# A hybrid encoder layer on one core: last rows stored unsummed, first feed-forward step reordered, last two down groups in eight banks, head pairs sharing state matmuls

## The chip, the cores and the metric

The kernel runs on one core of one Trainium2 chip. The metric is the device time of one execution in microseconds. Before the change it is 2442.91 us, the median of three runs (2440.92, 2442.91, 2445.68).

The engines that the text speaks of are TensorE (PE in the profile: matmuls, with their weight loads as PEld), VectorE (DVE), ScalarE (ACT), GpSimd (POOL), and SyncE (SP), whose queue here only issues DMAs.

## What is computed

One layer, for 2048 new positions of one stream and 64 of a second, running stream; model width 1024, feed-forward width 2816:

```
def mixer(xn, conv_prev, gla_prev, ...):
    z = xn @ w_in
    bg, cg, h, q, k, v, gr, r = jnp.split(z, SPLITS, axis=-1)
    cv, conv_new = causal_dwconv(cg * h, conv_prev, conv_w)
    y_conv = rmsnorm(bg * cv, g_conv)
    logg = log_sigmoid(gr @ w_alpha + b_alpha) / 16
    o, gla_new = gla(q, k, v, logg, gla_prev)      # 4 heads, chunks of 64
    y_gla = rmsnorm(o, g_gla) * silu(r)
    return concat([y_conv, y_gla]) @ w_out, conv_new, gla_new

def step(s, inp):                                  # inside gla, per chunk
    d, dsn = inp
    return d[..., None] * s + dsn, s
...
o = o_intra + jnp.einsum('nbhik,nbhkv->nbhiv', qt, s_start)

def conv_ffn(xn, prev, w_up, conv_w, w_down):
    u = xn @ w_up
    uc, new = causal_dwconv(u, prev, conv_w)       # width 3
    a, g = jnp.split(uc, 2, axis=-1)
    return (jax.nn.silu(g) * a) @ w_down, new

x = x + mixer(rmsnorm(x, norm1));  x = x + conv_ffn(rmsnorm(x, norm2));  y = rmsnorm(x, final_norm)
```

The outputs are y for both streams, the last two rows of each convolution's input, and the state of the four heads. Everything is float32.

## The kernel before

**Precision.** Nearly every product is done with split operands: an operand is a high part in a fast 32-bit matmul format (ScalarE's Copy makes it) and a low part, the rest (VectorE or GpSimd subtracts). A product is three matmuls: high by high, low by high, high by low (`product`, L1374 to L1376). The small matmuls of the attention group are plain float32.

**Blocks.** The positions are cut in three blocks of 768, 768 and 580 columns (512, a gap of 2, the 64 of the second stream, 2 of padding). First a mixer phase runs over the three blocks (0 to about 955 us of the span). Each position tile of 128 gets its attention outputs in `outputs_1` and `outputs_2`: per head, state (64 rows of a head, two heads stacked to 128 partitions) times the scaled queries, four matmuls of 64 columns each, accumulated in one PSUM bank (L1494, L1501). Queries of the other head of a pair are zeros in `q_exp[:, pair, head, :]`. Then a feed-forward phase runs over the three blocks, each in 22 steps f of 128 hidden channels (twice 128 columns of `w_up`).

**The up product of a step.** Two halves of the contraction (1024) by two halves of a block's columns by the two parts of `w_up` (a and g) would be eight half products. The kernel does seven (`NP = 7`) by Winograd's form of Strassen's scheme: operand i of the weights (`wq`, from `wu_raw` or, for i = 1, 3, 4, 6, from sums `wu_sum` that VectorE makes in `sum_up`) by operand i of the activations (`xo[i]`). The activations' operands are prepared once per block: operands 0, 2, 6 are plain quarters, operands 4, 1, 3, 5 are sums of quarters (`combine`, L1925 to L1930). All are stored to a DRAM tensor `x_ops` (L701 plain, L712 sums) and loaded back a block at a time (L586) into `xo_raw`; ScalarE makes the high part (`high_x`, L994), VectorE or GpSimd the low part (`low_x`, L1726 or L880). Product i of the block's first step waits for its own operand. VectorE combines the seven results (`r_1`, `r_2` L2051, `r_3` L2063, `put` L2015, L2081), then come the convolution taps (L1996), SiLU (ScalarE, L1026), the gate product (L2005), the hidden operand's high part (ScalarE, L1042) and low part (GpSimd, L891).

**The kept operands.** In block 0, ScalarE and GpSimd split all seven weight operands of each step; the four that are sums are stored to DRAM (`w_ops`, L576) and in blocks 1 and 2 loaded back (L582). ScalarE may overwrite a kept operand in `wq` for step 1 only when its store of step 0 has landed (`op_stored`, in `high_up`, L982).

**Down products.** A step's 12 (block 2: 10) down groups, one for each row tile and half of 1024 columns, run over the next two steps. They rotate through four PSUM banks (4 to 7), and VectorE adds each into `resid` (L1979; for the 64-row tile also L1984) before its bank is used again. After the last step come: the 10 groups of step 20, the first four of step 21, eight transposes of the convolutions' last rows, the other six; with them the final norm by tiles (`final_rstd` on ScalarE, L941 to L945; `final_scale` on VectorE, L1704; store L599). `y_n` has two slots, so the square of tile t waits for the store of tile t - 2.

**What sets the order.** Each engine's program is written out by hand, with counting semaphores between the engines. An engine executes its own in order, so that a waiting instruction holds everything behind it, and SP's DMA issues are in that order too. The places that the change touches are: the end of the mixer phase and step (0, 0) of the feed-forward phase (block 0, step 0); the step (1, 21), in which block 2's operands are prepared; and the end.

At the first place SP's program reads

```
for i, half, c0 in ((0, 0, 0), (2, 1, 0), (6, 1, c)):          # L701: x_ops of block 2, plain
    sp.dma_start(x_ops[b, i, :, :, 0:c], stash(b, half)[:, :, c0:c0 + c])...
if b == NB - 1: sp.wait_ge(wu_lo, splits(0, 0, 5)); load_up(0, 1)
sp.wait_ge(x_sums, sums_before(b + 1))                         # both combine calls done
if b == NB - 1:
    sp.wait_ge(ops_stored, 16 * 3 * NB)
    for i in range(5, NP): load_x_op(0, i)
for i, n in X_SUM.items(): sp.dma_start(x_ops[b, i, :, :, 0:c], tst[:, n, :, 0:c])...   # L712
...
sp.wait_ge(sums_stored, 16 * 4 * NB); load_down(0)             # then the store_op's of step 0
```

The stash of block 2 (`xs_last`, `xs_b`) lies where operands 5 and 6 of block 0 go, so those two are loaded only after it is stored.

## Time and profile before

| | us |
|---|---|
| median of three runs | 2442.91 |
| the profiled execution, its own time | 2440.73 |
| its span in the trace | 2439.0 |
| PE busy | 2329.7 (96%) |
| DVE busy | 1602.0 (66%) |
| POOL busy | 1161.3 (48%) |
| ACT busy | 974.4 (40%) |
| granted TensorE clock, mean | 0.989 of full |

All positions in time below are microseconds from the span's start. 1.7 us of the profiled execution's time lie outside the span. A row of the timeline gives the start, the time, the engine, the line, the operation with output and inputs, a count where several equal ones were merged, and in square brackets the idle time of the engine just before and what released it. Lines are those of the kernel before. A matmul's record overlaps the next one's, so its pace is read from the distance of two starts.

### The profile page before, as it was taken

Reading aid. Unit: us, or ns where it says so; the run is one execution under the profiler, and the core shown is the slowest. Engines: PE = TensorE matmul, PEld = TensorE weight load, DVE = VectorE, ACT = ScalarE, POOL = GpSimd, SP = SyncE. Lnnn points to the kernel's source line nnn. Section 1 sums busy time; section 2 is a strip of 40 time slices with the busy share of each in tenths; the row PEclk is TensorE's granted clock in tenths of the full one; section 3 lists DMA queues with packets and bytes.
Section 4 is the critical chain, followed back from the end, with each engine's and each line's share of the span. In section 5 each row is a group of like instructions: output and inputs, shape, how many; then the busy total and the mean of one; then the engine's idle time right before and its main releaser. Section 6 shows DMA issues by size and latency. Waiting matters only on the chain. (4 is left out here: it accounts for less than half of the span.)

```text
span 2439.0 us, 39246 instructions
## 1 busy us (share of the span) xinstructions
PE 2329.7 (96%) x13090; PEld 2127.6 (87%) x13090; DVE 1602.0 (66%) x2415; ACT 974.4 (40%) x1879; POOL 1161.3 (48%) x1125
## 2 busy tenths in 40 slices
PE   7999999999999998599999999999999998999996
PEld 6899878899788986599999998899999997999995
DVE  2046671155650667599889888676676677878787
ACT  4333353333453434344444445433333345344443
POOL 3222323222523336687787786444444454555552
PEclk9999999999999999799999999999999999999998
DMA  5111335111452233744444446644444466555552
GB/s 163 52 52 44 121 113 177 44 52 44 143 187 76 72 121 133 270 175 155 167 160 155 169 158 248 240 142 150 156 142 151 154 211 233 194 193 198 193 196 78
DMA packets 260718, 358.59 MB, mean 147 GB/s; under 512 B 12284, under 2 KB 198481, under 8 KB 260625
## 3 DMA queue, kind: packets, MB, share of 16 engines
...
HBM read 278.32 MB, written 78.97 MB: 146 GB/s over the span
## 5 line engine op out<-in xcount | busy, mean ns | idle before, releaser
L1374 PE MATMUL ps<-xo,wq 128*128 128x384 f32 (+1 forms) x1848 | 599.7, 325 | 41.7 <-DVE xo L1726 17.1
L1375 PE MATMUL ps<-xo,wq 128*128 128x384 f32 (+1 forms) x1848 | 598.6, 324 | 0.0
L1376 PE MATMUL ps<-xo,wq 128*128 128x384 f32 (+1 forms) x1848 | 598.3, 324 | 0.0
L1979 DVE TENSOR_TENSOR resid<-resid,ps 128x512 f32<-128x512 f32 (+1 forms) x748 | 489.9, 680 | 74.7 <-PE ps L1376 46.1
L471 POOL TENSOR_TENSOR w_lo<-raw,w_hi 128x512 fp32r<-128x512 f32 x192 | 251.1, 1334 | 575.4 <-ACT w_hi L464 575.4
L872 POOL TENSOR_TENSOR wq<-wu_raw,wq 128x256 fp32r<-128x256 f32 x396 | 384.7, 995 | 94.1 <-ACT wq L982 94.1
L1374 PEld LDWEIGHTS ps<-xo,wq 128*128 128x128 f32 x1848 | 350.6, 190 | 63.3 <-issue 36.4
L1375 PEld LDWEIGHTS ps<-xo,wq 128*128 128x128 f32 x1848 | 351.2, 190 | 20.3
L1376 PEld LDWEIGHTS ps<-xo,wq 128*128 128x128 f32 x1848 | 351.2, 190 | 0.0
L1374 PE MATMUL ps<-xt_hi,w_hi 128*128 128x384 f32 (+4 forms) x960 | 316.5, 330 | 6.4 <-DVE xt_lo L1718 3.3
L1996 DVE SCALAR_TENSOR_TENSOR up_y<-up_u,params,up_y 128x768 f32<-128x768 f32 (+1 forms) x264 | 287.2, 1088 | 49.5 <-ACT up_y L1018 30.8
L1375 PE MATMUL ps<-xt_hi,w_lo 128*128 128x384 f32 (+4 forms) x960 | 309.9, 323 | 0.0
L1376 PE MATMUL ps<-xt_lo,w_hi 128*128 128x384 f32 (+4 forms) x960 | 309.8, 323 | 0.0
L1374 PE MATMUL ps<-wd_hi,hid_hi 128*128 128x512 f32 x704 | 276.3, 393 | 11.9 <-DVE resid L1979 11.4
L1376 PE MATMUL ps<-wd_lo,hid_hi 128*128 128x512 f32 x704 | 277.4, 394 | 0.0
L1375 PE MATMUL ps<-wd_hi,hid_lo 128*128 128x512 f32 x704 | 274.6, 390 | 0.0
L897 POOL TENSOR_TENSOR wd_lo<-wd_raw,wd_hi 128x512 fp32r<-128x512 f32 x132 | 173.1, 1333 | 154.9 <-ACT wd_hi L1049 154.9
L891 POOL TENSOR_TENSOR hid_lo<-up_y,hid_hi 128x384 fp32r<-128x384 f32 (+1 forms) x132 | 120.5, 935 | 166.1 <-ACT hid_hi L1042 166.1
L1374 PEld LDWEIGHTS ps<-xt_hi,w_hi 128*128 128x128 f32 x960 | 182.0, 190 | 18.5 <-issue 8.4
L872 POOL TENSOR_TENSOR wq<-wu_sum,wq 128x256 fp32r<-128x256 f32 x176 | 161.6, 944 | 71.8 <-ACT wq L982 70.6
L1375 PEld LDWEIGHTS ps<-xt_hi,w_lo 128*128 128x128 f32 x960 | 182.1, 190 | 5.5 <-issue 0.5
L1376 PEld LDWEIGHTS ps<-xt_lo,w_hi 128*128 128x128 f32 x960 | 181.8, 189 | 5.0
...
## 6 DMA issues: line engine op xcount, KB each, us to landing
...
```

The costliest lines, as they stand in the source:

```text
L471: last = pool.tensor_tensor(w_lo[:, s, r], raw[:, s, r], w_hi[:, s, r].bitcast(F32), ALU.subtract)
L872: last = pool.tensor_tensor(wq[:, WQ_AT[i], 1, r], src[:, r], wq[:, WQ_AT[i], 0, r].bitcast(F32), ALU.subtract)
L891: last = pool.tensor_tensor(hid_lo[:, par, r], up_y[:, 0, r], hid_hi[:, par, r].bitcast(F32), ALU.subtract)
L897: last = pool.tensor_tensor(wd_lo[:, par, r], wd_raw[:, r], wd_hi[:, par, r].bitcast(F32), ALU.subtract)
L1374: pe.matmul(out, lh, rh, start=(first and n == 0), stop=False, skip_group_check=skip)
L1375: pe.matmul(out, ll, rh, start=False, stop=False, skip_group_check=skip)
L1376: last = pe.matmul(out, lh, rl, start=False, stop=end, skip_group_check=skip)
L1979: last = dve.tensor_tensor(resid[0:m, t, s], resid[0:m, t, s], ps[0:m, bank, :], ALU.add)
L1996: dve.scalar_tensor_tensor(y, up_u[:, m, tap:tap + w], params[:, FFN_TAP + tap, bass.ds(m * NF + f, 1)], y, ALU.mult, ALU.add).then_inc(su ...
```

## The change

It has four parts.

- **Last rows stored unsummed.** `combine` is no longer called for block 2. Its fourth plain quarter is stored instead of the four sums, and the sums are made on VectorE in step (1, 21) from the quarters loaded back (`sum_late`, four subtractions of 128 x 1160 elements, two inputs from SBUF each; two of the quarters lie in a new tile `x_late`).
- **First feed-forward step reordered.** In block 0 the low parts of operands 2 and 4 move from GpSimd to VectorE. ScalarE makes the high parts of operands 5 and 6 before it splits step 1's weights, VectorE makes `sum_up` of step 1 after their low parts. SP waits for the four plain stores, loads operands 5 and 6, then the weights of step 1, `w_down`, then stores the kept operands. VectorE now waits for the four stores ahead of `r_3`.
- **Last two steps' down groups in eight banks.** A group's matmuls of step 20 and of step 21 accumulate in the same bank (`FINAL_BANKS`), so VectorE adds each group once. The 64-row tile comes first (`FINAL_ORDER`) and is done with three matmuls a step. The transposes move to the end of PE's program, and their copies from VectorE to ScalarE. In `finish_up` of the last step the tap product is ahead of `keep_rows`.
- **Head pairs.** `outputs_1` and `outputs_2` do two matmuls with an output of 2 x 64 columns in place of four of 64.

`wu_raw` and `wu_sum` also change their places, and the slots in them.

```diff
 NP = 7
-S1, S2, S3, S4 = 0, 1, 2, 3
-A_RAW = {0: 0, 2: 1, 5: 3}
+S3, S4, S1, S2 = 0, 1, 2, 3
+A11, A12, A21, A22 = 2, 3, 0, 1
+A_RAW = {0: A11, 2: A12, 5: A22}
 A_SUM = {1: S2, 3: S3, 4: S1, 6: S4}
+SUM_ORDER = [S1, S2, S3, S4]
...
+LATE_B12, LATE_B22 = 1, 6
+LATE_ORDER = [4, 1, 3, 5]
 HEAD_SHARE = {12: [0, 0, 0, 0, 1, 2, 2], 10: [0, 0, 0, 0, 1, 1, 2]}
 TAIL_SHARE = {12: [2, 2, 2, 1, 0, 0, 0], 10: [2, 2, 1, 1, 0, 0, 0]}
+FINAL_ORDER = [4, 0, 1, 2, 3]
+FINAL_BANKS = [4, 5, 6, 7, 0, 3, 1, 2, 4, 5]
+TAIL_BANKS = [6, 7]
 LAST_HEAD_SHARE = [0, 0, 0, 2, 2, 2, 2]
...
-                for i, half, c0 in ((0, 0, 0), (2, 1, 0), (6, 1, c)):
+                if b == NB - 1:
+                    sp.wait_ge(gap_zero, 8)
+                for i, half, c0 in [(0, 0, 0), (2, 1, 0), (6, 1, c)] + [(LATE_B12, 0, c)] * (b == NB - 1):
                     sp.dma_start(x_ops[b, i, :, :, 0:c], stash(b, half)[:, :, c0:c0 + c]).then_inc(ops_stored, 16)
-                if b == NB - 1:
+                if b < NB - 1:
+                    sp.wait_ge(x_sums, sums_before(b + 1))
+                    for i, n in X_SUM.items():
+                        sp.dma_start(x_ops[b, i, :, :, 0:c], tst[:, n, :, 0:c]).then_inc(sums_stored, 16)
+                else:
+                    sp.wait_ge(ops_stored, 16 * (3 * NB + 1))
+                    for i in range(5, NP):
+                        load_x_op(0, i)
                     sp.wait_ge(wu_lo, splits(0, 0, 5))
                     load_up(0, 1)
-                sp.wait_ge(x_sums, sums_before(b + 1))
-                if b == NB - 1:
-                    sp.wait_ge(ops_stored, 16 * 3 * NB)
-                    for i in range(5, NP):
-                        load_x_op(0, i)
-                for i, n in X_SUM.items():
-                    sp.dma_start(x_ops[b, i, :, :, 0:c], tst[:, n, :, 0:c]).then_inc(sums_stored, 16)
-                if b == NB - 1:
                     second[b].wait(sp, "turned", 2 * nt)
-                    sp.wait_ge(sums_stored, 16 * 4 * NB)
                     load_down(0)
...
-                act.wait_ge(xo_loaded[i], 16 * (b + 1))
                 v = [t[:, XO_AT[i], n, :].rearrange("p (k c) -> p k c", k=4)[:, :, 0:c] for t, n in ((xo, 0), (xo_raw, 1))]
+                if b < NB - 1 or i in (0, 2):
+                    act.wait_ge(xo_loaded[i], 16 * (b + 1))
+                elif i in X_SUM:
+                    act.wait_ge(x_late_sums, LATE_ORDER.index(i) + 1)
+                else:
+                    act.wait_ge(x_late_loaded, 32)
+                    act.wait_ge(up_done, NP * b * NF)
+                    v[1] = x_late[:, 1].rearrange("p (k c) -> p k c", k=4)
                 act.activation(v[0], v[1], ACT.Copy).then_inc(xo_high, 1)
...
+                at_end = b == NB - 1 and is_last(f)
+                if not at_end:
+                    keep_rows(b, f)
                 wait(act, h_lo, g)
                 taps_start(b, 0, f).then_inc(y_a, 1)
+                if at_end:
+                    keep_rows(b, f)
...
-                if edge == 0:
+                if edge == 0 and b:
...
-                if more:
+                if more and not first_of_all:
...
+                if first_of_all:
+                    high_x(b, 6)
+                    high_up(nb, nf, 0)
+                    high_up(nb, nf, 1)
...
-                    for h in range(HEADS):
-                        last = pe.matmul(ps[:, B_O, h * P:h * P + CHUNK], s[:, h // 2, :], q_exp[:, h // 2, h % 2, 0:CHUNK],
+                    for q in range(2):
+                        last = pe.matmul(two_heads(q)[:, :, 0:CHUNK], s[:, q, :], q_exp[:, q, :, 0:CHUNK],
...
-                    for h in range(HEADS):
-                        last = pe.matmul(ps[:, B_O, h * P + CHUNK:(h + 1) * P], gla_s[:, h // 2, :],
-                                         q_exp[:, h // 2, h % 2, CHUNK:P], start=False, stop=True, skip_group_check=True)
+                    for q in range(2):
+                        last = pe.matmul(two_heads(q)[:, :, CHUNK:P], gla_s[:, q, :],
+                                         q_exp[:, q, :, CHUNK:P], start=False, stop=True, skip_group_check=True)
                     mix.inc(last, "d2")
...
+            def final_groups(numbers, part):
+                for n in numbers:
+                    t, h = FINAL_ORDER[n // 2], n % 2
+                    c0, m = tile_cols(b, t)
+                    cols = slice(h * 512, (h + 1) * 512)
+                    rows_hi, rows_lo = ((hid_hi[:, part, c0:c0 + m], hid_lo[:, part, c0:c0 + m]) if m == P else
+                                        (hid_s[:, part, 0:DEC], hid_s[:, part, DEC:2 * DEC]))
+                    last = product(ps[0:m, FINAL_BANKS[n], :], [(rows_hi, rows_lo, wd_hi[:, part, cols], wd_lo[:, part, cols])],
+                                   first=part == 0, final=part == 1)
+                    if part:
+                        last.then_inc(down_done, 1)
+            summed = 4 + groups_before_final(b)
             down_ready(b, NF - 2)
-            for share in tail_shares(b, NF - 2):
-                down(b, NF - 2, 0, share)
+            pe.wait_ge(bank_free, summed)
+            final_groups(range(0, 4), 0)
+            pe.wait_ge(c11_read, NB * NF)
+            final_groups(range(4, 6), 0)
+            pe.wait_ge(c21_read, NB * NF)
+            final_groups(range(6, 7), 0)
+            pe.wait_ge(c12_read, NB * NF)
+            final_groups(range(7, 8), 0)
             down_ready(b, NF - 1)
-            down(b, NF - 1, 1, range(0, 4))
-            pe.wait_ge(y_a, NB * NF)
+            final_groups(range(0, 8), 1)
+            for n in (8, 9):
+                pe.wait_ge(bank_free, summed + n - 7)
+                for part in range(2):
+                    final_groups([n], part)
+            pe.wait_ge(h_hi, NB * NF)
+            pe.wait_ge(bank_free, summed + 4)
...
-                last = pe.transpose(ps[0:w, i // 4, (i % 4) * P:(i % 4 + 1) * P], src[:, i % 2, :], ident[:, :])
+                last = pe.transpose(ps[0:w, TAIL_BANKS[i // 4], (i % 4) * P:(i % 4 + 1) * P], src[:, i % 2, :], ident[:, :])
...
+            def sum_late(i):
+                c = HALF[NB - 1]
+                def raw_x(i):
+                    return xo_raw[:, XO_AT[i], 1, :].rearrange("p (k c) -> p k c", k=4)[:, :, 0:c]
+                b12, b22 = (x_late[:, n].rearrange("p (k c) -> p k c", k=4) for n in range(2))
+                left, right = {4: (b12, raw_x(0)), 1: (b22, raw_x(4)), 3: (b22, b12), 5: (raw_x(2), raw_x(1))}[i]
+                dve.wait_ge(up_done, NP * (NB - 1) * NF - NP + i + 1)
+                dve.wait_ge(x_late_loaded, 32)
+                if i == 4:
+                    dve.wait_ge(xo_loaded[0], 16 * NB)
+                if i == 1:
+                    dve.wait_ge(x_late_sums, 1)
+                if i == 5:
+                    dve.wait_ge(xo_loaded[2], 16 * NB)
+                    dve.wait_ge(x_late_sums, 2)
+                dve.tensor_tensor(raw_x(i), left, right, ALU.subtract).then_inc(x_late_sums, 1)
             def low_x(b, i):
+                if i not in LOW_BY_V[b]:
+                    return
                 c = HALF[b]
...
+                        low_x(0, 2)
                         n2.wait(dve, "scaled", nt)
                         sum_up(0, 1)
-                        n2.wait(dve, "hi", 2 * 3)
-                        done = combine(b, *PIECES[b][3][0], done)
                 if nxt:
...
-                    last_combine()
+                    low_x(b, 3)
+                    low_x(b, 4)
...
-                if b == 0 and not is_last(f):
+                first_of_all = b == 0 and edge == 0
+                if b == 0 and not is_last(f) and not first_of_all:
...
+                if first_of_all:
+                    dve.wait_ge(ops_stored, 16 * (3 * NB + 1))
...
+                if first_of_all:
+                    sum_up(g + 1, 0)
+                    sum_up(g + 1, 1)
+                if at_last and b + 1 == NB - 1:
+                    sum_late(4)
+                    sum_late(1)
+                    sum_late(3)
```

PE at the attention outputs of one tile. Before, four matmuls for the state in each of the two places:

```order
L1494 MATMUL ps<-q_exp,gla_s 128x64 x4
L1501 MATMUL ps<-q_exp,gla_s 128x64 x4
```

and now:

```order
L1558 MATMUL ps<-q_exp,gla_s 128x2x64 x2
L1565 MATMUL ps<-q_exp,gla_s 128x2x64 x2
```

Four matmuls become two with twice the columns.

ACT from its table load at the end of the mixer phase, before (`xo<-xo_raw` is a high part of an activation operand, here 3, 4, 5, 6 in that order; `wq` a weight operand's):

```order
574 L1279 ACT_TABLE_LOAD
575 L982 ACTIVATE wq<-wu_sum 128x512
576 L994 ACTIVATE xo<-xo_raw 128x1536
577 L982 ACTIVATE wq<-wu_sum 128x512
578 L982 ACTIVATE wq<-wu_raw 128x512
579 L982 ACTIVATE wq<-wu_sum 128x512
580 L994 ACTIVATE xo<-xo_raw 128x1536
581 L982 ACTIVATE wq<-wu_raw 128x512
582 L982 ACTIVATE wq<-wu_sum 128x512
583 L1312 ACTIVATE up_u<-ps 128x384
584 L994 ACTIVATE xo<-xo_raw 128x1536
```

and now, from the same table load:

```order
574 L1328 ACT_TABLE_LOAD
575 L1018 ACTIVATE wq<-wu_sum 128x512
576 L1038 ACTIVATE xo<-xo_raw 128x1536 x2
577 L1018 ACTIVATE wq<-wu_sum 128x512
578 L1018 ACTIVATE wq<-wu_raw 128x512
579 L1018 ACTIVATE wq<-wu_sum 128x512
580 L1362 ACTIVATE up_u<-ps 128x384
581 L1038 ACTIVATE xo<-xo_raw 128x1536 x2
582 L1018 ACTIVATE wq<-wu_raw 128x512
583 L1018 ACTIVATE wq<-wu_sum 128x512
```

Rows 581 and 582 before are step 1's weight operands 0 and 1, the second of which needs the store of step 0's; operands 5 and 6 (one row now) have moved ahead of both.

VectorE in step (1, 21), before (L1979 adds a down group, L1726 is a low part, for operand 0 and then 1 of block 2; L2081 frees a PSUM bank; L1996 are taps):

```order
796 L1979 TENSOR_TENSOR resid<-resid,ps 128x512
797 L1726 TENSOR_TENSOR xo<-xo_raw,xo 128x4x290
798 L2081 TENSOR_TENSOR up_u<-ps,r_65 128x384
799 L1979 TENSOR_TENSOR resid<-resid,ps 128x512 x2
800 L1726 TENSOR_TENSOR xo<-xo_raw,xo 128x4x290
801 L1996 SCALAR_TENSOR_TENSOR up_y<-up_u,params,up_y 128x768 x2
```

and now:

```order
789 L2089 TENSOR_TENSOR resid<-resid,ps 128x512
790 L1829 TENSOR_TENSOR xo_raw<-x_late,xo_raw 128x4x290 x2
791 L1829 TENSOR_TENSOR xo_raw<-x_late 128x4x290
792 L1839 TENSOR_TENSOR xo<-xo_raw,xo 128x4x290
793 L2198 TENSOR_TENSOR up_u<-ps,r_65 128x384
794 L2089 TENSOR_TENSOR resid<-resid,ps 128x512 x2
795 L1829 TENSOR_TENSOR xo_raw<-xo_raw 128x4x290
796 L1839 TENSOR_TENSOR xo<-xo_raw,xo 128x4x290
797 L2106 SCALAR_TENSOR_TENSOR up_y<-up_u,params,up_y 128x768 x2
```

Three late sums stand ahead of the bank's release, the fourth behind it.

## Rows read from the trace of the kernel before

**Rows 1.** The page, part 1: busy time and share of the span.

```profile
PE 2329.7 (96%) x13090; PEld 2127.6 (87%) x13090; DVE 1602.0 (66%) x2415; ACT 974.4 (40%) x1879; POOL 1161.3 (48%) x1125
```

**Rows 2.** Waits of PE, whole span: waited for; us in total, times, longest.

```profile
PE ps L1374 <- DVE xo L1726: 17.1, 1, 17.1
...
PE ps L1374 <- POOL xo L880: 7.4, 1, 7.4
```

**Rows 3.** Timeline of PE at the first feed-forward step.

```profile
1001.84 0.66 PE L1374 MATMUL ps<-xo,wq 128*128 128x384 f32 x1 [17.12 <-DVE xo L1726]
...
1017.46 0.41 PE L1374 MATMUL ps<-xo,wq 128*128 128x384 f32 x1 [2.23 <-DVE r L2051]
```

**Rows 4.** Timeline of ACT at the same place.

```profile
997.57 0.63 ACT L982 ACTIVATE wq<-wu_sum 128x512 fp32r<-128x512 f32 x1 [17.68 <-DMA w_ops<-wq]
...
998.47 1.47 ACT L994 ACTIVATE xo<-xo_raw 128x1536 fp32r<-128x1536 f32 x1
```

**Rows 5.** Timeline of SP's queue at the same place.

```profile
963.38 0.55 SPq L701 DMA_DIRECT2D x_ops<-xs_last  x1
...
978.13 5.75 SPq L712 DMA_DIRECT2D x_ops<-tst  x4
992.36 2.12 SPq L576 DMA_DIRECT2D w_ops<-wq  x3
```

**Rows 6.** Time to landing: line 701 in 955 to 975, then line 586 in 920 to 1010.

```profile
DMA to landing us min/median/max: 3.4/5.9/7.1
...
DMA to landing us min/median/max: 4.1/5.7/7.8
```

**Rows 7.** Timeline of DVE in the first step.

```profile
981.01 1.18 DVE L1736 TENSOR_TENSOR wu_sum<-wu_raw 128x512 f32<-128x512 f32 x1 [5.12 <-DMA wu_raw<-in_w_up_dram]
...
999.98 1.76 DVE L1726 TENSOR_TENSOR xo<-xo_raw,xo 128x1536 fp32r<-128x1536 f32 x1 [14.98 <-ACT xo L994]
```

**Rows 8.** Timeline of PE at the attention outputs of a tile.

```profile
831.94 1.05 PE L1487 MATMUL ps<-v_tok,k_end_t 128*128 128x128 f32 x8
832.83 1.06 PE L1491 MATMUL ps<-att,v_tok 128*128 128x128 f32 x8
833.72 1.00 PE L1494 MATMUL ps<-q_exp,gla_s 128*128 128x64 f32 x8
834.65 0.69 PE L1456 MATMUL ps<-w_al,gate_in 32*128 32x256 f32 x2
...
841.75 1.00 PE L1501 MATMUL ps<-q_exp,gla_s 128*128 128x64 f32 x8
842.58 0.66 PE L1462 MATMUL ps<-tri,lg 128*128 128x128 f32 x4
...
846.30 1.02 PE L1509 MATMUL ps<-o_sq,ones 128*128 128x512 f32 x2
```

**Rows 9.** Busy time by windows: PE, PEld, DVE, ACT, POOL; clock, DMA.

```profile
100.00:200.00 100.00, 98.98 (x560) 89.24 (x559) 41.03 (x95) 34.80 (x72) 25.29 (x20) 1.00 0.15 44
...
2000.00:2020.00 20.00, 18.23 (x109) 16.38 (x109) 19.47 (x27) 9.06 (x18) 17.23 (x17) 1.00 0.43 144
```

**Rows 10.** Timeline of DVE, then of POOL, in step (1, 21).

```profile
1994.50 1.50 DVE L1726 TENSOR_TENSOR xo<-xo_raw,xo 128x1160 fp32r<-128x1160 f32 x1 [0.83 <-ACT xo L994]
...
1993.48 3.69 POOL L897 TENSOR_TENSOR wd_lo<-wd_raw,wd_hi 128x512 fp32r<-128x512 f32 x2 [4.75 <-ACT wd_hi L1049]
```

**Rows 11.** Timelines at the end: PE, POOL, ACT, SP's queue.

```profile
2409.55 0.50 PE L1374 MATMUL ps<-wd_hi,hid_hi 128*128 128x512 f32 x1 [3.62 <-DVE resid L1979]
...
2410.04 1.43 POOL L891 TENSOR_TENSOR hid_lo<-up_y,hid_hi 128x256 fp32r<-128x256 f32 x2
...
2418.93 1.06 ACT L941 ACTIVATE y_n<-resid 128x1024 f32<-128x1024 f32 x1 [7.92 <-DVE resid L1979]
...
2432.29 1.88 SPq L781 DMA_DIRECT2D out_dram<-tails_out  x4
...
2435.57 0.53 SPq L599 DMA_DIRECT2D out_dram<-y_n  x1
```

146 lines of the change are left out of this document (85 added, 61 removed).

## The prediction

> **What bounds the kernel now.** I read the page's busy times first: PE is busy for 2329.7 of 2439.0 us, 96%, DVE 66%, POOL 48% [rows 1]. The reader is to see that only two things can shorten this kernel: less work on PE where PE is full, or fewer and shorter holes in PE's row. So the waits of PE came next. Its two largest single waits, 17.1 us for the low part of an activation operand from DVE and 7.4 us for one from POOL, stand at one place [rows 2], and PE's timeline puts the longer one at 1001.84, in the first feed-forward step, ahead of product 5 [rows 3]. Then I followed that wait back by engine. DVE made that low part at 999.98 after 14.98 us idle for ScalarE's high part [rows 7]. ScalarE made the high part at 998.47, behind a weight operand for which it had waited 17.68 us until a kept operand was stored [rows 4]. SP issued that store at 992.36, behind the four stores of sums of 978.13, whose landing it awaits ahead of `load_down` [rows 5]. Nothing of this chain belongs to operand 5 itself: it is queueing on ScalarE and SP. Last, the windows: in the mixer phase PE is busy for 98.98 of 100 us, so a matmul saved there shortens the time; in 2000 to 2020, where block 2 begins, DVE is busy for 19.47 of 20 us, so that DVE sets the pace there [rows 9].
>
> **First step.** The change takes operands 5 and 6 out of that queueing. What is late next is their own path through memory: four stores, their landing, two loads, a high part, a low part. The first store is issued at 963.38 [rows 5]. Of the three before, the slowest landed 7.1 us after its issue [rows 6]; the third is issued some 1.3 us after the first, so that all were there at about 971.8. For a fourth of the same size I add 1.2 us, an estimate from the distance at which the others are issued: 973.0. The loads: between 4.1 and 7.8 us to landing [rows 6]; I take 4.1, the row of a load into an empty queue, as it is here: 977.1. High part 1.47 [rows 4], low part 1.76 [rows 7]: product 5 starts at 980.4, 21.4 us ahead of 1001.84.
>
> A part is given back. The four sums of step 1's weights, the first of which took 1.18 us at 981.01 [rows 7], filled idle time ahead of operand 5 and now stand between operand 6's low part and the release of product 5's bank. Four of them are at most 4.7 us; they begin in what was DVE's wait for product 5, and I put 1.4 us on the path, which ends in `r_2` of step 1. PE waited for that until 1017.46 [rows 3], 15.6 us behind the start of product 5. Now 980.4 + 15.6 + 1.4 = 997.4. **Term A: -20.0 us.** The removed combine calls and the moved low parts of operands 2 and 4 shorten the 7.4 us wait, but this buys nothing more: whatever PE finishes earlier, it waits for operand 5. DVE's new wait for the four stores holds `r_3` until 973; behind it stand only the low parts of 5 and 6, later anyway. The store of step 0's kept operands now comes from SP some 16 us earlier than at 992.36. Bounds: with 7.8 us for the load and a further 3.5 us for the stores, -12.6; with no give-back and a load right behind the third store, -22.6, and with PE's catching up on its clock a little more, -24.
>
> **Head pairs.** Eight records of 64 columns (four matmuls) take 833.72 to 834.65, 0.93 us, at line 1494 and 841.75 to 842.58, 0.83 us, at line 1501; eight records of 128 columns at line 1487 take 831.94 to 832.83, 0.89 us [rows 8]. So a record costs 0.11 us with 64 columns and with 128: doubling the columns is free. Four records remain in each place, 0.445 us. Line 1494 runs for 17 tiles and line 1501 for 16: 17 x (0.93 - 0.445) + 16 x (0.83 - 0.445) = 8.2 + 6.2. PE is full there [rows 9]. **Term B: -14.4 us.** Bounds: nothing, if DVE and ScalarE between the two places take over, and -16, if also the edges of each group shrink. The output over two strips of a bank is not in the trace for this line; line 1509 has such an output, and is bounded below.
>
> **The end.** The hidden operand's low part is done at 2410.04 + 1.43 = 2411.5 [rows 11], 0.4 us earlier with `keep_rows` moved: 2411.1. Until then PE does eight groups of step 20 (24 matmuls at the 0.23 us between two starts, 5.5 us) without waiting for VectorE. Before it did four of them, 2.7 us, and then stopped for 3.62 us until 2409.55 [rows 11], so it is free at 2403.2 and will be through at 2408.7. Behind 2411.1 the first tile needs six matmuls, 1.4 us, and an add of 0.7: the first square at 2413.4 instead of 2418.93 [rows 11], -5.5 us. From there the tiles follow at the pace of the two slots of `y_n`, as before. Against it: PE idles for 2.4 us, and I give 0.6 us for a lower clock behind that; two copies on ScalarE, 0.5 us on the path; a last store of 128 rows, not 64, 0.6 us. For it: SP's eight tail stores, 3.3 us from 2432.29 to the last store at 2435.57 [rows 11], stand less in its way, 0.8 us. **Term C: -4.6 us**, between 0 and -7.
>
> **Block 2's late sums.** Four subtractions of 1160 elements are added to VectorE in step (1, 21). The low part of the same size with as many inputs took 1.50 us at 1994.50 [rows 10]: 6.0 us. Idle there is 0.83 us [rows 10], and then DVE is full [rows 9], so the rest moves everything behind: the taps, ScalarE's SiLU, the first product kept, PE. **Term D: +5.2 us.** Queued behind the first three are the bank's release and three down adds, for which PE waits; GpSimd's low part of operand 2 waits for the fourth. What could hide it: fewer operand loads (four in place of seven) on a busy DMA. Bounds: +1 and +12.
>
> The row beside it shows two GpSimd subtractions of 3.69 us, 1.85 us each, overlapping that low part of 1.50 us [rows 10]. The Trainium skill, "SBUF — State Buffer", on the two physically separate sides, says that VectorE's instructions with two SBUF inputs and GpSimd's take one shared port pair exclusively for a whole instruction. By that rule each late sum could wait for one GpSimd instruction. The trace agrees in part: DVE's instruction was hardly stretched, GpSimd's were.
>
> **The sum** is made against the profiled execution's 2440.73 us: -20.0 - 14.4 - 4.6 + 5.2 = -33.8, so 2406.9. The median of the runs shown is 2.2 us above that execution; I name 2407.
>
> **Rivals.**
> - *The path through memory is slow.* The loads share the queues with weights and take the 7.8 us of the rows, the stores 3.5 us more [rows 6]. For it: SP issues 2 MB more right behind. Against: they are first in the queue. Term A is -12.6: 2414.3.
> - *The head pairs buy nothing.* The recurrence over tiles becomes the bound: shorter matmuls turn into waits of the same length. Against it: PE idles for 1 us in 100 there [rows 9], with 7 us of other matmuls between the two places [rows 8]. 2406.9 + 14.4 = 2421.3.
> - *The late sums wait for GpSimd's instructions*, one each: 4 x 1.85 = 7.4 us more [rows 10]. Against it: the low part beside GpSimd took 1.50. 2414.3.
> - *Slower than before.* A matmul over two strips of a bank streams at the price of line 1509's records, which also write several strips: 1.02 us for two, 0.51 each [rows 8]. 132 records are then 67.3 us against 29.1 now (17 x 0.93 + 16 x 0.83), +38.2 instead of -14.4: 2459.5. It decides from 0.37 us a record, where 132 x 0.37 - 29.1 eats the other terms' 19.4. Against it: line 1509 has four times the columns, which explains its price.
>
> **Chances.** Forecast 0.62; slow path 0.12; no gain from pairs 0.10; late sums 0.08; slower 0.04; better than forecast, by the lower bounds of A and C, 0.04. The range 2395 to 2420 leaves out the slower case, the pairs' full loss and a little of each tail. A measurement of this kernel can tell 0.2%, about 4.9 us, from no change: faster 0.94, same 0.02, slower 0.04.
>
> **What would show it.** Right: product 5 of the first step within 2 us of 980, counted from the same start of the phase; lines 1558 and 1565 with 132 records in all, half of before, at a pace near 0.11 us; PE's wait in step (2, 0) and (2, 1) longer by about 5 us; the last store's issue 4 to 6 us sooner relative to the last up product. Wrong: a wait of ScalarE for `x_ops` loads beyond 980, new PE waits in the mixer phase, or a hole at step 1's first product for weights that come later.

## The result and the profile after

The changed kernel takes 2420.57 us (median of four runs, 2416.00 to 2421.14) against 2443.64: a ratio of 0.9908, 95% interval 0.9896 to 0.9920. That is 23 us less, where 34 were forecast; the time lies just above the range. The profiled execution's span is 2419.2 us, 19.8 below 2439.0.

Two executions of one kernel differ by up to 5 us, as much as some parts here are worth. So each execution is cut into stages at points that both kernels have. The marks are ScalarE's first `k_end_t`, the first `x_ops` store of block 2, the SiLU of steps (0, 3), (1, 3), (2, 3) and (2, 21), and the end of the span. The marks of before (timelines of ACT; the store is in [rows 5]):

```profile
128.17 0.77 ACT L1148 ACTIVATE k_end_t<-ps 64x256 f32<-64x256 f32 x2 [0.51 <-PE ps L1474]
...
1076.60 0.85 ACT L1026 ACTIVATE up_y<-up_y 128x768 f32<-128x768 f32 x1 [2.52 <-DVE up_y L1996]
...
2404.66 0.69 ACT L1026 ACTIVATE up_y<-up_y 128x578 f32<-128x578 f32 x1 [1.75 <-DVE up_y L1996]
```

and those of the changed kernel, the second from SP's queue:

```profile
128.69 0.77 ACT L1197 ACTIVATE k_end_t<-ps 64x256 f32<-64x256 f32 x2 [0.51 <-PE ps L1534]
...
957.78 0.55 SPq L735 DMA_DIRECT2D x_ops<-xs_last  x1
...
1055.36 0.85 ACT L1070 ACTIVATE up_y<-up_y 128x768 f32<-128x768 f32 x1 [2.74 <-DVE up_y L2106]
...
2390.87 0.69 ACT L1070 ACTIVATE up_y<-up_y 128x578 f32<-128x578 f32 x1 [1.75 <-DVE up_y L2106]
```

All stages, in us, of these two and of the kernels below (one profiled execution each; the time is the median of all its runs; the kernel before, run again beside the later ones, took 2440.9 to 2442.5):

| kernel | mixers (to x_ops) | first steps (to 0,3) | (0,3) to (1,3) | (1,3) to (2,3) | last SiLU to end | time |
|---|---|---|---|---|---|---|
| before | 835.2 | 113.2 | 512.3 | 498.8 | 34.3 | 2443.6 |
| changed | 829.1 | 97.6 | 513.4 | 505.1 | 28.3 | 2420.6 |
| pairs_alone | 828.3 | 114.2 | 514.2 | 500.2 | 34.4 | 2434.8 |
| no_pairs | 835.8 | 97.3 | 514.4 | 505.0 | 28.3 | 2428.2 |
| before_short_tap | 835.2 | 112.5 | 513.2 | 497.3 | 34.3 | 2440.2 |
| after_short_tap | 826.1 | 97.4 | 512.3 | 503.4 | 28.4 | 2418.8 |
| two_after_x | 838.6 | 97.0 | 514.9 | 505.1 | 28.2 | 2429.9 |
| two_after_y | 824.3 | 97.3 | 512.5 | 506.6 | 27.2 | 2414.7 |
| before_two_after_y | 835.8 | 112.7 | 512.3 | 496.6 | 34.3 | 2441.4 |
| short_sums_1 | 828.1 | 98.3 | 513.2 | 506.8 | 27.3 | 2424.0 |
| stores_first | 828.4 | 98.8 | 513.6 | 505.9 | 28.5 | 2421.9 |
| stores_between | 828.2 | 98.0 | 513.1 | 504.8 | 28.3 | 2420.8 |
| resid_later | 828.9 | 98.0 | 512.4 | 504.8 | 27.2 | 2418.1 |
| no_late_sums | 828.4 | 96.9 | 514.1 | 497.1 | 27.2 | 2412.5 |
| late_sum_early | 828.1 | 97.0 | 514.4 | 503.9 | 27.3 | 2417.8 |
| best | 838.5 | 96.8 | 515.0 | 502.6 | 26.2 | 2426.5 |
| tail_order | 829.3 | 97.7 | 511.9 | 503.8 | 26.0 | 2416.8 |
| sum_and_tail | 828.9 | 98.9 | 512.1 | 503.7 | 24.8 | 2415.2 |
| three_edits | 823.0 | 97.2 | 512.9 | 503.8 | 24.7 | 2413.9 |

The start and the stage from (2, 3) to (2, 21), 317.0 us in every kernel, are left out. The mixers' stage and the end repeat within 1.3 us where their code is the same, the others within 2 to 3.6. Of the end's spread, TensorE's clock is the reason (below). So the change is worth -6.1 in the mixers, -15.6 in the first steps, +6.3 at block 2's beginning and -6.0 at the end.

The page, part 1, answers to [rows 1]:

```profile
PE 2320.1 (96%) x12962; PEld 2113.1 (87%) x12962; DVE 1586.5 (66%) x2397; ACT 975.5 (40%) x1881; POOL 1142.3 (47%) x1117
```

128 matmul records are gone and PE's busy time is only 9.6 us shorter, but the span is 19.8 us shorter: half of the gain is idle time of PE. In the window that [rows 9] shows as 98.98 of 100 us busy there is now idle time:

```profile
100.00:200.00 100.00, 97.57 (x540) 87.43 (x539) 40.90 (x98) 34.86 (x73) 25.65 (x20) 1.00 0.16 45
```

**The pairs.** PE's timeline at the places of [rows 8]:

```profile
829.16 0.61 PE L1558 MATMUL ps<-q_exp,gla_s 128*128 128x128 f32 x4
829.70 0.69 PE L1516 MATMUL ps<-w_al,gate_in 32*128 32x256 f32 x2
...
836.79 0.61 PE L1565 MATMUL ps<-q_exp,gla_s 128*128 128x128 f32 x4
837.24 0.61 PE L1522 MATMUL ps<-tri,lg 128*128 128x128 f32 x4
```

The four records take 0.54 us (829.16 to 829.70) and 0.45 us (836.79 to 837.24) to the next group's start, where eight took 0.93 and 0.83. Start to start a place saves 0.39 and 0.38 us: 17 x 0.39 + 16 x 0.38 = 12.7 us. The stage is shorter by 6.1. The rest stands in PE's waits, here of 120 to 957 (columns as in [rows 2]):

```profile
PE ps L1434 <- POOL w_lo L485: 2.3, 6, 0.6
PE ps L1522 <- DVE lg L1887: 2.3, 4, 0.6
PE ps L1530 <- DVE k_end L1902: 2.0, 3, 0.8
```

Of before, the same stretch to 962.7 has 1.0 us for `w_lo`, 0.3 for `k_end` and no wait for `lg`:

```profile
PE ps L1374 <- POOL w_lo L471: 1.0, 3, 0.6
...
PE ps L1470 <- DVE k_end L1789: 0.3, 1, 0.3
```

These three grew by 5.3 us. All of PE's waits in the stretch came to 23.3 us before and to 29.7 now: of the 12.7 us that the records save, 6.4 are waited again, which leaves 6.3, and the stage is shorter by 6.1.

**The first steps.** PE, then ACT, then SP's queue, answering to [rows 3 to 5]:

```profile
974.10 0.66 PE L1434 MATMUL ps<-xo,wq 128*128 128x384 f32 x1 [5.03 <-issue]
...
988.73 0.66 PE L1434 MATMUL ps<-xo,wq 128*128 128x384 f32 x1 [4.25 <-ACT r L1024]
994.29 0.41 PE L1434 MATMUL ps<-xo,wq 128*128 128x384 f32 x1 [1.92 <-DVE r L2156]
...
1002.41 0.41 PE L1434 MATMUL ps<-xo,wq 128*128 128x384 f32 x1 [1.45 <-DVE r L2173]
```
```profile
979.86 0.63 ACT L1018 ACTIVATE wq<-wu_sum 128x512 fp32r<-128x512 f32 x1 [3.95 <-DMA w_ops<-wq]
...
982.82 0.92 ACT L1062 ACTIVATE up_y<-up_u,params 128x768 f32<-128x768 f32 x1
```
```profile
968.95 4.39 SPq L615 DMA_DIRECT2D wd_raw<-in_w_down_dram  x1
973.45 1.56 SPq L598 DMA_DIRECT2D w_ops<-wq  x3
...
988.99 1.73 SPq L583 DMA_DIRECT2D wu_raw<-in_w_up_dram  x2
```

The reader is to see that product 5 (974.10) comes 16.3 us behind the first store, and that PE then meets waits of 4.25, 1.92 and 1.45 us, where before had one of 2.23. ScalarE stands for a kept operand's store until 979.86, with `taps_start` (982.82) and `r_1` behind it.

**Block 2's late sums.** DVE, then POOL, in step (1, 21), answering to [rows 10]:

```profile
1973.52 2.41 DVE L1829 TENSOR_TENSOR xo_raw<-x_late,xo_raw 128x1160 f32<-128x1160 f32 x1
1976.06 2.24 DVE L1829 TENSOR_TENSOR xo_raw<-x_late,xo_raw 128x1160 f32<-128x1160 f32 x1
1978.22 1.35 DVE L1829 TENSOR_TENSOR xo_raw<-x_late 128x1160 f32<-128x1160 f32 x1
```
```profile
1973.41 1.30 POOL L936 TENSOR_TENSOR wd_lo<-wd_raw,wd_hi 128x512 fp32r<-128x512 f32 x1 [4.75 <-ACT wd_hi L1097]
1974.66 2.41 POOL L936 TENSOR_TENSOR wd_lo<-wd_raw,wd_hi 128x512 fp32r<-128x512 f32 x1
```

The four rows read as turns. GpSimd's first subtraction takes 1.30 us and ends at 1974.71; VectorE's, begun at 1973.52, ends at 1975.93, 1.2 us behind that. GpSimd's second, begun at 1974.66, ends at 1977.07, 1.1 us behind VectorE's first, and VectorE's second ends at 1978.30, 1.2 us behind that. So each waited for the instruction that the other engine had begun before it. The pairs take 4.79 us on VectorE and 3.67 us on GpSimd; the fourth sum, at 1982.44, again takes 1.35.

**The end.** PE, ACT and SP's queue, answering to [rows 11]:

```profile
2397.34 0.44 PE L1434 MATMUL ps<-wd_hi,hid_s 128*64 128x512 f32 x1 [2.46 <-POOL hid_lo L930]
```
```profile
2400.47 1.06 ACT L977 ACTIVATE y_n<-resid 64x1024 f32<-64x1024 f32 x1 [3.63 <-DVE resid L2230]
...
2412.67 1.06 ACT L977 ACTIVATE y_n<-resid 128x1024 f32<-128x1024 f32 x1 [1.52 <-DMA out_dram<-y_n]
```
```profile
2412.87 1.88 SPq L815 DMA_DIRECT2D out_dram<-tails_out  x4
2414.78 1.31 SPq L818 DMA_DIRECT2D out_dram<-tails_out  x4
2416.14 0.35 SPq L631 DMA_DIRECT2D out_dram<-y_n  x1
```

The first square comes 9.6 us behind the last SiLU, before 14.3; the last store still stands behind the eight tail stores, by 0.4 us (`y_n` is ready at 2415.69).

TensorE's clock has a part in this. Behind PE's wait of 2.46 us it was granted at 0.50 of full, its lower level (1.2 GHz), in this execution; at the same place of no_late_sums, whose end has the same code and where PE waited 2.45 us, it stayed at the higher one:

```profile
2398.00:2401.00 3.00, 3.00 (x9) 2.00 (x8) 1.36 (x2) 0.53 (x1) 0.00 (x0) 0.50 0.00 0
```
```profile
2389.00:2392.00 3.00, 3.00 (x15) 2.34 (x14) 2.73 (x4) 1.34 (x3) 0.00 (x0) 1.00 0.00 0
```

The first square comes 8.8 us behind the last SiLU there, and the end takes 27.2 us instead of 28.3. The table's last stage falls into two groups by this alone: with the changed kernel's end, 28.2 to 28.5 us in six executions in which the clock fell and 27.2 to 27.3 in five in which it did not.

### The profile page after: what moved, and what is told of

It is laid out like the page before. It is cut to its first block and busy times, and to the rows that moved or that the text cites. A ratio compares the mean times of both kernels' runs of the same rounds, so it can differ in the third digit from the quotient of the medians.

```text
span 2419.2 us, 38967 instructions
## 1 busy us (share of the span) xinstructions
PE 2320.1 (96%) x12962; PEld 2113.1 (87%) x12962; DVE 1586.5 (66%) x2397; ACT 975.5 (40%) x1881; POOL 1142.3 (47%) x1117
## 5 line engine op out<-in xcount | busy, mean ns | idle before, releaser
L2089 DVE TENSOR_TENSOR resid<-resid,ps 128x512 f32<-128x512 f32 (+1 forms) x728 | 477.2, 680 | 76.1 <-PE ps L1436 45.3
L906 POOL TENSOR_TENSOR wq<-wu_raw,wq 128x256 fp32r<-128x256 f32 x396 | 378.2, 978 | 118.2 <-ACT wq L1018 118.2
```

Source lines behind the costliest of these rows:

```text
L906: last = pool.tensor_tensor(wq[:, WQ_AT[i], 1, r], src[:, r], wq[:, WQ_AT[i], 0, r].bitcast(F32), ALU.subtract)
L2089: last = dve.tensor_tensor(resid[0:m, t, s], resid[0:m, t, s], ps[0:m, bank, :], ALU.add)
```

## The experiments

**Where the pairs' gain went.** Theory W: PE's saved time runs into chains of VectorE, ScalarE and GpSimd, and half comes back as waits. The rivals are in the expectations.

*pairs_alone* is before with lines 1558 and 1565 of the changed kernel; *no_pairs* undoes them in the changed kernel (one of its two places):

```diff
-for q in range(2):
-    last = pe.matmul(two_heads(q)[:, :, 0:CHUNK], s[:, q, :], q_exp[:, q, :, 0:CHUNK], ...)
+for h in range(HEADS):
+    last = pe.matmul(ps[:, B_O, h * P:h * P + CHUNK], s[:, h // 2, :], q_exp[:, h // 2, h % 2, 0:CHUNK], ...)
```

> The kernel before with the head pairs alone; computes the same. Theory W (half is given back as waits): the two traces put 33 groups of four wide records 0.39 us below the groups of eight, 12.9 us in all, but in the mixer phase of the changed kernel only some 6 us of that reach the end, since PE then waits for lg and k_end from VectorE and w_lo from GpSimd at places where it did not wait before. It expects 6 us less than before (5 to 7.5), 2437.6 us. Theory P (the prediction's term B, and the rest lost elsewhere through some tie with the other parts): 14.4 us less, 2429. Rival N (the pairs buy nothing by themselves): 2443.6.

> The changed kernel with one matmul a head again; computes the same. Theory W: 6 us slower than the changed kernel, 2426.6 us (2425.5 to 2428). Theory P: 14.4 slower, 2435. Rival N: as the changed kernel, 2420.6.

Measured: pairs_alone 2434.80, ratio 0.9969 (0.9957 to 0.9981), mixers 828.3; no_pairs 2428.24, ratio 0.9941 (0.9928 to 0.9955), mixers 835.8. The pairs are worth 6.9 us alone and 6.7 beside the rest (835.8 - 829.1). PE's waits come and go with them, 30.6 us in all with the pairs alone and 23.9 without them in the changed kernel. Of pairs_alone:

```profile
PE ps L1374 <- POOL w_lo L471: 2.4, 6, 0.6
PE ps L1462 <- DVE lg L1778: 2.3, 4, 0.6
PE ps L1470 <- DVE k_end L1793: 2.0, 3, 0.8
```

and of no_pairs (no wait for `lg`):

```profile
PE ps L1434 <- POOL w_lo L485: 1.0, 3, 0.6
PE ps L1530 <- DVE k_end L1902: 0.6, 3, 0.3
```

*after_short_tap* and *before_short_tap* shorten VectorE's part, PE's work unchanged:

```diff
+elif tap == 0:
+    last = dve.scalar_tensor_tensor(y[:, 0:1], u[:, 0:1], wt, y[:, 0:1], ALU.mult, ALU.add)
```

> The changed kernel, where the last tap of the mixer's convolution runs over one column in place of 384 (290 in block 2): 36 VectorE instructions of some 1.6 us become short, PE's work stays the same; the output leaves that tap out. Theory W, in its form that VectorE's row is what the saved PE time runs into: the waits of PE for lg (2.3 us in the phase) and for k_end (2.0) go, and with them 3 to 4.5 us: 2417 us. Rival S (these waits are for ScalarE's share of the chain, or are shifted to another place of the same chain): under 1 us, 2420.

> The kernel before with the same short tap; the output leaves that tap out. Theory W: PE hardly waits for lg and k_end here (0 and 0.3 us), so VectorE's shorter row buys 1 us or less: 2442.6 us. Were VectorE's load itself on the path everywhere in the mixer phase, this would gain as much as in the changed kernel, 3 to 4.5 us.

Measured: 2418.75, ratio 0.9905 (0.9890 to 0.9920), and 2440.20, ratio 0.9992 (0.9983 to 1.0001). The whole times can't tell the effect from the spread; the stage can: 826.1 against 828.1 to 829.3 with the pairs, and 835.2 against 835.2 without. The waits of after_short_tap fell from 2.3 to 0.7 and from 2.0 to 1.2:

```profile
PE ps L1530 <- DVE k_end L1902: 1.2, 3, 0.8
...
PE ps L1522 <- DVE lg L1887: 0.7, 4, 0.2
```

So VectorE's row is part of what the pairs ran into, with 2 to 3.2 us where I expected 3 to 4.5. It is 40.90 of 100 us busy there, and it is late at a place, not full.

*two_after_x* and *two_after_y* move one of the products of the convolution. A tile's three steps (X, Y, Z) have 1, 1 and 2 products behind them; the first makes this 2, 1, 1, the second 1, 2, 1. *before_two_after_y* is before with the latter.

```diff
-upto = (n + 1) * len(groups) // len(steps)
+upto = min(((n + 1) * len(groups) + len(steps) // 3) // len(steps), len(groups))   # two_after_x: 2 * len(steps) // 3
```

> The changed kernel, where the two products of the convolution that stand between a tile's third step and the next tile's first stand between its first step and its second instead; the same work in another order, computes the same. Theory W (PE's new waits are for a chain of VectorE and ScalarE of fixed length that has one product, 5.3 us, to run in): the waits for lg (2.3 us) go; those for k_end (2.0) stay; from the first k_end_t to the first x_ops store 827 us in place of 829. Rival F (the chain from a tile's scores to the next tile's outputs, which now has one product, takes over): waits of the same size or larger for k_end_t, v_tok, att or the state appear, 829 to 833 us.

> The changed kernel, where the second of the two products that stand between a tile's third step and the next tile's first stands between its second and third step; computes the same. Theory W: the waits for k_end (2.0 us), a chain of VectorE and ScalarE that runs between these two steps, go; those for lg (2.3) stay. 827 us from the first k_end_t to the first x_ops store in place of 829. Rival F: what now has one product to run in, from a tile's scores to the next tile's outputs, takes over as it did with two products after the first step (838.6 us, waits for gla_y, conv_y and k_end): 831 to 839.

> The kernel before with the second of the two products after a tile's third step put after its second step; computes the same. Theory W (the spacing gives back what the pairs' shorter matmuls turned into waits): without the pairs PE does not wait for lg and 0.3 us for k_end, so from the first k_end_t to the first x_ops store it takes 834 to 836 us, as before (835.2): 2441 us. Rival G (the spacing is better in itself): some 830.5, 4.8 less, 2437.

Measured: two_after_x 2429.92, ratio 0.9948 (0.9931 to 0.9964), mixers 838.6: rival F, and beyond its range, with new and longer waits:

```profile
PE ps L1530 <- DVE k_end L1902: 5.5, 2, 2.7
...
PE ps L1551 <- DVE gla_y L1928: 2.6, 1, 2.6
PE ps L1434 <- DVE conv_y L1976: 2.4, 3, 0.9
```

These waits are half of the price. The stage is 9.5 us longer than the changed kernel's; PE's waits are 4.6 us longer in sum (34.3 against 29.7), and PE is busy 4.3 us longer (803.2 against 798.9) with as many matmuls, at a mean granted clock of 0.99 against 1.00 of full. Behind the wait of 2.73 us that ends at 201.21, which is 0.59 us at this place in the changed kernel, the clock was granted at 0.83 of full over 195 to 215 us, against 1.00 in the changed kernel's 100 to 200.

two_after_y 2414.73, ratio 0.9889 (0.9871 to 0.9908), mixers 824.3: 4.8 us less than the changed kernel, more than I expected. No wait for `lg` is left, `k_end` is at 1.0, `conv_y` at 2.4 instead of 0.6. I had expected `k_end` to go and `lg` to stay; the product stands between the second and third step, so that `k_end` has its room, but why `lg` went too is not isolated. before_two_after_y 2441.35, ratio 1.0000 (0.9990 to 1.0009), mixers 835.8: the spacing alone is worth nothing. With it the pairs are worth 835.8 - 824.3 = 11.5 us, nearly all of the 12.7 that the records save (PE's waits: 24.9 us with the spacing alone, 26.3 with both). So the records do save what they seem to, and the waits are what took it back.

**The give-back in the first steps.**

*short_sums_1* shortens the four weight sums of step 1; *stores_first* moves the stores of the kept operands:

```diff
+if isinstance(g, int) and g == 1:   # short_sums_1: each of the four sums over one column
...
```
```diff
+store_op(0, 1)
 sp.wait_ge(wu_lo, splits(0, 0, 5))
 load_up(0, 1)
+store_op(0, 3)
+store_op(0, 4)
 second[b].wait(sp, "turned", 2 * nt)
 load_down(0)
...
-for i in KEPT:
-    if i < 6:
-        store_op(f, i)
```

> The changed kernel with the four weight sums of step 1 over one column each, 3.1 us less on VectorE between operand 6's low part and the release of product 5's bank; step 1's weights are wrong, so the output leaves that part out. Theory K: no change, since ScalarE's wait for the store ends later than the sums; stage from the x_ops store to the fourth SiLU 97.6 us, within 0.5. Rival V: 1.4 us or more less (the prediction put 1.4 us of them on the path, at most 4.7).

> The changed kernel, in which SP issues the stores of step 0's kept operands 1, 3 and 4 ahead of load_down(0) (operand 1's ahead of load_up(0, 1) too); computes the same. Theory K: the give-back in the first steps comes from ScalarE, which stands at 979.86 until the store of kept operand 1 has landed, 3.95 us, with taps_start, r_1 and step 1's splits behind it; the stores are issued at 973.45, behind a load_down that holds SP for 4.39 us. It expects from the first x_ops store to the fourth SiLU some 3 us less than the changed kernel's 97.6 us (2 to 4.5), as the gated end is c21 at 980.5 and the weights of step 2 come sooner too: 2417.5 us. Rival V (VectorE's four sums for step 1 and its later order set the give-back): under 0.5 us. Rival Q (the queue is full, so that stores ahead delay load_up by as much as they gain): none, or up to 1.5 us slower.

Measured: short_sums_1 2423.95, ratio 0.9926 (0.9909 to 0.9942), first steps 98.3. The sums that I had put on the path are not on it: the release by `r_2` comes 36.4 us behind the first store (992.85 - 956.46), 36.5 in the changed kernel. stores_first 2421.94, ratio 0.9915 (0.9898 to 0.9931), 98.8: no gain, theory K in this form has fallen and rival Q stands. SP's queue shows why:

```profile
967.42 0.33 SPq L598 DMA_DIRECT2D w_ops<-wq  x1
967.81 3.65 SPq L583 DMA_DIRECT2D wu_raw<-in_w_up_dram  x2
971.50 3.95 SPq L598 DMA_DIRECT2D w_ops<-wq  x2
```

In the changed kernel one load held SP for 4.39 us at this point; now the two loads issued there take 3.65 us and the two stores behind them 3.95. Step 1's weights land later in turn. ScalarE waits for a sum of the later weights instead, until 980.18:

```profile
980.18 0.63 ACT L1018 ACTIVATE wq<-wu_sum 128x512 fp32r<-128x512 f32 x1 [2.80 <-DVE wu_sum L1851]
```

*stores_between* uses the time before that point; *resid_later* takes 1 MB from behind it:

```diff
+store_op(0, 1)                          # behind the four x_ops stores
+sp.wait_ge(wu_summed, 4)
+sp.wait_ge(wu_lo, splits(0, 0, 2))
+load_up_first(0, 1)
...
+sp.dma_start(wu_raw[:, A21:A21 + 2, :]...)      # the other half, where load_up(0, 1) stood
+store_op(0, 3)
+store_op(0, 4)
```
```diff
-for t in range(TILES[0]):
+for t in range(4):
     load_resid(0, t)
...
 load_up(*then)                           # load_up(0, 2)
+if b == 0 and edge == 0:
+    for t in range(4, TILES[0]):
+        load_resid(0, t)
```

> The changed kernel, in which SP issues the store of kept operand 1 and the first half of step 1's weights in the time in which it waits for the four x_ops stores to land (961.6 to 966.3), the other half of the weights where the whole stood, and the stores of kept operands 3 and 4 ahead of load_down(0); computes the same. Theory Q (the queue is full from 966 on, 3.65 to 4.4 us in which SP can't issue, so what is moved into that stretch only pushes something else; what counts is to use the time before it): product 5 starts as before (16.3 us behind the first x_ops store, at most 1 us later), the store of operand 1 has landed long before ScalarE needs it, and from the first x_ops store to the fourth SiLU 95 us (94 to 96.5) in place of 97.2 (96.9 to 97.6 in five kernels). Rival X (the bytes put ahead of the loads of operands 5 and 6 delay them by as much): product 5 1.5 to 3 us later and 97 us or more for the stage.

> The changed kernel, where the loads of the last two tiles of resid (1 MB of the 3 MB issued at 975) are issued behind step 2's weights instead of ahead of step 0's and step 1's kept stores; computes the same. Theory Q (bytes queued ahead): step 2's weights, which landed some 8 to 9 us after their issue at 988.99, land 1.5 to 3 us sooner, and from the first SiLU to the fourth 67.2 us in place of 68.3 to 69.0 (five kernels; 69.9 and 70.2 in two). Rival O (the order of VectorE and ScalarE, with the queue hidden behind it): 68.3 or more.

Measured: stores_between 2420.81, ratio 0.9919 (0.9902 to 0.9935), first steps 98.0. Rival X: product 5 starts 19.5 us behind the first store (at 956.09), not 16.3, and PE waits 9.00 us for it; `r_1` then costs 2.2 us instead of 4.25.

```profile
975.56 0.66 PE L1438 MATMUL ps<-xo,wq 128*128 128x384 f32 x1 [9.00 <-issue]
```

resid_later 2418.09, ratio 0.9899 (0.9882 to 0.9915), first steps 98.0. Step 2's weights did come sooner (the first sum 8.0 us behind the loads' issue, 9.9 in the changed kernel), and from the first SiLU to the fourth it took 68.1 us, between theory Q's 67.2 and rival O's 68.3; product 5 stood 17.7 us behind the first store here, so that the stage as a whole did not shrink, within its spread of 2 us. So three other orders of the same transfers end within 1.2 us above the changed kernel's 97.6. That the bytes and not their order set it fits all three, but it was not shown by a kernel with fewer of them.

**Block 2's beginning.** *no_late_sums* loads the four operands (from operand 0's place) instead of summing them; *late_sum_early* moves one sum:

```diff
-if b == NB - 1 and i not in (0, 2):
+if b == NB - 1 and i == LATE_B22:
     return
...
-sum_late(4); sum_late(1); sum_late(3)   # and sum_late(5)
...
```
```diff
 adds(3)
+if at_last and b + 1 == NB - 1:
+    sum_late(3)
...
     sum_late(1)
-    sum_late(3)
```

> The changed kernel without block 2's late sums: operands 4, 1, 3 and 5 of block 2 are loaded from memory as before, from operand 0's place, since the sums are stored nowhere (so block 2's output is wrong). Theory L: the sums on VectorE are what block 2's beginning costs; from block 1's fourth SiLU to block 2's fourth SiLU the changed kernel takes 505.1 us (503.4 to 505.1 in three kernels), those without the sums 498.8 to 500.2; it expects 499.5, 5.5 us less: 2415 us. Rival M (the price lies in the two loads of x_late, which stay, or in the new places of the waits): 503 or more.

> The changed kernel with the late sum of operand 3, which needs neither of the other sums nor a bank, ahead of VectorE's 1.40 us of idle time before product 4 is put (at 1970.8), and out of the row behind it, where two sums took 4.79 us beside GpSimd's 3.67 us; computes the same. Theory L: VectorE is full behind that point, so 1.35 us go, from block 1's fourth SiLU to block 2's fourth 503.5 us. Rival C (a sum that overlaps GpSimd's low part of the weights is stretched wherever it stands, and what it fills was needed): 505, no change.

Measured: no_late_sums 2412.54, ratio 0.9883 (0.9866 to 0.9899), stage 497.1, 8.0 us less than the changed kernel's, in a stage with a spread of 3 us. A mark inside it is sharper. The SiLU of step (1, 21) comes 412.95 us behind that of (1, 3) in every kernel without late sums, 419.75 in every one with all four behind product 4: the sums cost 6.8 us. late_sum_early 2417.78, ratio 0.9900 (0.9884 to 0.9917): that distance is 418.48, 1.3 us less, as expected of one sum in idle time; the other two still take 4.79 us beside GpSimd:

```profile
1970.40 1.36 DVE L1829 TENSOR_TENSOR xo_raw<-x_late 128x1160 f32<-128x1160 f32 x1
...
1973.17 4.79 DVE L1829 TENSOR_TENSOR xo_raw<-x_late,xo_raw 128x1160 f32<-128x1160 f32 x2
```

**The end, and a version below both.**

*tail_order*; *sum_and_tail* adds late_sum_early to it, *best* also two_after_x, *three_edits* two_after_y in its place:

```diff
-if t == TILES[b] - 1:
+if t == TILES[b] - 2:
     sp.wait_ge(tails_ready, 2)
...
+if b == NB - 1:
+    junk = squares_2[0:m, :]     # ScalarE's wait for stored[i % 2] moves to VectorE's scale
```

> The changed kernel with two edits at its end: the square of a final tile writes its values to an unused place instead of to the slot of y_n, so that VectorE and not ScalarE waits for the slot's store, and the eight tail stores are issued one output store earlier. Computes the same. The changed kernel's ScalarE waits 1.52 us for the store of the third tile (2412.67), and the last store is issued at 2416.14 behind eight tail stores of 3.2 us. Theory E: the last store is issued 1.8 us sooner, from the last SiLU to the end 26.5 us in place of 28.3 (28.3 or 28.4 in seven kernels). Rival: the store of tile 3, now behind the tail stores, delays the end by as much: 28.3.

> Three edits on the changed kernel that compute the same: the late sum of operand 3 in VectorE's idle time (measured before: 2.6 us), the end's two edits (expected 1.8 us) and the two products after a tile's first step (expected 2). 2420.6 - 6.4 = 2414 us; were the third edit worth nothing or a loss of 4 us, 2416 to 2420.

> Two edits on the changed kernel that compute the same: the late sum of operand 3 in VectorE's idle time, and the end's two edits. Alone they took 1.3 us and 1.3 us off the two stages around block 2's beginning, and 2.3 us off the stage from the last SiLU to the end. They don't share an engine's row or a wait, so they should add up: 4.9 us less than the changed kernel, 2415.7 us, 0.9888 of before.

> The changed kernel with the late sum of operand 3 in VectorE's idle time, the end's two edits, and the second product between a tile's second and third step; computes the same. The three work in separate stages and should add up: 824.3 us from the first k_end_t to the first x_ops store, 503.9 or less from block 1's fourth SiLU to block 2's, 26 from the last SiLU to the end: 9.7 us less than the changed kernel, 2411 us, 0.987 of before.

Measured: tail_order 2416.76, ratio 0.9899 (0.9882 to 0.9915), end 26.0: 2.3 us less than 28.3, both with the clock's fall. (The expectation's "28.3 or 28.4 in seven kernels" does not hold: of the kernels measured by then with this end, four took 28.3 to 28.5 and three 27.2 or 27.3.) *best* 2426.47, ratio 0.9939 (0.9923 to 0.9956): its third edit lost what it lost alone, which was not known when *best* was planned. sum_and_tail 2415.24, ratio 0.9895 (0.9879 to 0.9912). three_edits 2413.88 (2409.65 to 2415.68), ratio 0.9884 (0.9868 to 0.9901); its stages have the expected sizes, its median is 3 us above the expected 2411. By the medians it is the fastest that leaves nothing out, though its interval overlaps that of the changed kernel; the stages, 6.1, 1.3 and 3.6 us shorter than the changed kernel's, are the better evidence. Of the 3.6 us, 1.1 are the clock, which did not fall in the ends of sum_and_tail (24.8) and three_edits (24.7): against 27.2 the two edits are worth 2.5. The last store no longer stands behind the tails (it is issued at 2404.63, as `y_n` is ready); the one before it, ready at 2402.99, still does, by 0.5 us:

```profile
2402.18 1.31 SPq L818 DMA_DIRECT2D out_dram<-tails_out  x4
2403.54 1.44 SPq L631 DMA_DIRECT2D out_dram<-y_n  x2
```

## Why the prediction was wrong, step by step

**Head pairs (term B, forecast -14.4, measured -6.1, and -6.7 and -6.9 by the two kernels): the failed step.** "PE is full there" was read as "every matmul saved shortens the time". The records themselves behaved as forecast, 128 columns as cheap as 64, except that four take 0.54 and 0.45 us and not 0.445 twice: 1.7 us of the miss. The other 6.4 us became waits, most of them for VectorE and GpSimd. The rival that the pairs buy nothing named this mechanism and I gave it 0.10 as an all-or-nothing case; it took half. 98.98 us busy of 100 say that PE waits little now, not how much later its suppliers could be asked: slack is not in the busy share. The place to read it was the 7 us of other matmuls between the two steps, which I used as an argument for safety without laying VectorE's and ScalarE's chain against it.

**First step (term A, forecast -20.0, measured -15.6).** The path through memory was right: product 5 stands 16.3 us behind the first store, forecast 17.0 (980.4 - 963.38); "slow path" did not happen. The give-back was mis-sized. From product 5 to the release by `r_2` it is 20.2 us (994.29 - 974.10) and not 15.6 + 1.4, and up to the SiLU of step (0, 3) another 1.9 us are lost (61.1 us against 59.1). Its cause was also wrong: VectorE's four sums cost nothing (short_sums_1). What the trace shows in their place is ScalarE's wait for a kept operand's store, with `r_1` behind it; but with that store issued earlier (stores_first) ScalarE waited as long for weights, and three other orders of the transfers gained nothing. So what sets the give-back stays open; that it is the bytes in flight fits and was not tested. The prediction counted that store's earlier issue as a help and did not ask who waits for it.

**Block 2's late sums (term D, forecast +5.2, measured +6.3 here, +6.8 at the SiLU of (1, 21)).** Right in mechanism; the term `4 x 1.50` was too small. Two of the four ran beside GpSimd's pair and took 2.41 and 2.24 us (4.79 for both), where the two others took 1.35: 7.5 us in all. So the rival with GpSimd was there by some 2 us, for two sums and not four, and at some 1.0 us each and not 1.85. The Trainium skill, "SBUF — State Buffer", on the two physically separate sides, has the two engines take a shared port pair in turn, for a whole instruction each. The trace agrees with its numbers: each of the two waited for the rest of one GpSimd subtraction, and GpSimd's second for the rest of VectorE's first, while GpSimd's first, which began before VectorE's, took 1.30 us, as its like do (1.28 to 1.31 in block 2). The prediction read the rows of before as agreeing only in part, because VectorE's low part took 1.50 us. Split by instruction, GpSimd's pair took 1.30 us (from 1993.48) and 2.44, which says the same as now:

```profile
1994.73 2.44 POOL L897 TENSOR_TENSOR wd_lo<-wd_raw,wd_hi 128x512 fp32r<-128x512 f32 x1
```

The low part began at 1994.50, 0.3 us before GpSimd's first subtraction ended, so that it had little to wait for; the 1.85 us was the mean of 1.30 and 2.44.

**The end (term C, forecast -4.6, measured -6.0).** Right: the first square came 4.7 us sooner (forecast 5.5 less 0.6 for the clock), the rest better than forecast by 1.6 us. The allowance for a lower clock was needed and too small: its fall cost 0.8 us up to the first square and 1.1 us at the end, and where it did not fall the end took 27.2 us, which would be -7.1. The one for a larger last store was not needed: from its issue to the end it is 3.1 us (2419.2 - 2416.14), before 3.4. Which other term was mis-sized is not isolated.

Together: -33.8 forecast; B +8.3, A +4.4, D +1.1 and C -1.4 make -21.4 in one execution's stages, and start and middle stage, whose code is the same, add 1.7: -19.8 (rounded). Both of the larger misses point the same way, which is why the time left the range though the end was better than forecast. By the medians of the runs it is -23.1.
